# The last expert chunk summed through a choice matrix instead of a store and a gather, in a fused transformer layer on one core

**Profile.** The page is one execution under the profiler, slowest core; times in us unless marked ns, Lnnn a source line. Parts: engine busy times, 40 slices in busy tenths (PEclk is TensorE's granted clock), DMA queues, the critical chain, the costliest instruction groups (busy, mean ns, idle before and its releaser), DMA issues.

```text
span 1028.7 us, 13148 instructions
## 1 busy us (share of the span) xinstructions
PE 982.3 (95%) x4584; PEld 791.8 (77%) x4584; DVE 847.5 (82%) x772; ACT 582.1 (57%) x486; POOL 135.0 (13%) x166
## 2 busy tenths in 40 slices
PE   5999999999999989899999999999999999999885
PEld 5778888777777856788888888888888888888752
DVE  5898748388873568899999999999999999999956
ACT  1343221267762234677777777777777777777700
POOL 3012200221223422000000000000000000000012
PEclk9999999999999979999999999999999999999988
DMA  9999935645535158999999999999999999999525
GB/s 329 341 353 407 410 124 126 244 123 164 164 123 194 56 163 294 344 403 388 391 389 401 386 385 379 402 389 383 378 413 391 390 377 413 393 380 388 231 86 200
DMA packets 93837, 316.20 MB, mean 307 GB/s; under 512 B 7408, under 2 KB 7504, under 8 KB 93808
## 3 DMA queue, kind: packets, MB, share of 16 engines
q1 hardware_dynamic: 82720, 280.54, 72.9%
q0 software_dynamic: 7392, 25.80, 6.8%
q10 hardware_dynamic: 3696, 9.48, 2.3%
HBM read 290.08 MB, written 25.72 MB: 307 GB/s over the span
## 4 chain that ended last, share of the span: by engine, by line
PE 86%; DVE 7%; DMA 3%; issue 2%; ACT 1%; POOL 0%; SPq 0%; DVEq 0%; POOLq 0%; ACTq 0%
PE ps L1051 73%; PE ps L1384 3%; DMA RAW_f<-in_w_mod_dram 1%; PE ps L1236 1%; PE ps L1193 1%; PE ps L1324 1%; PE ps L1065 1%; PE ps L1223 1%; PE ps L1203 1%; PE ps L1035 1%; PE ps L1181 1%; PE ps L1170 1%; PE ps L1221 1%; DMA RAW_f<-expert_rows,dest 1%; DVE stats L1740 0%
## 5 line engine op out<-in xcount | busy, mean ns | idle before, releaser
L1051 PE MATMUL ps<-SPLIT_f32r,RE_f32r 128*128 128x512 f32 x2576 | 610.9, 391 | 6.5 <-DVE RE_f32r L1923 6.5
L1051 PEld LDWEIGHTS ps<-SPLIT_f32r,RE_f32r 128*128 128x128 f32 x2576 | 482.4, 188 | 106.9 <-issue 6.3
L1904 DVE TENSOR_TENSOR SPLIT_f32r<-RAW_f,SPLIT_f32r 128x2048 fp32r<-128x2048 f32 x204 | 464.2, 2290 | 47.8 <-ACT SPLIT_f32r L917 44.5
L917 ACT ACTIVATE SPLIT_f32r<-RAW_f 128x2048 fp32r<-128x2048 f32 x204 | 391.3, 1920 | 155.1 <-PE ps L1051 154.5
L1051 PE MATMUL ps<-RA_f32r,SPLIT_f32r 128*128 128x512 f32 x320 | 102.3, 397 | 2.1 <-DVE RE_f32r L1528 2.1
L1051 PEld LDWEIGHTS ps<-RA_f32r,SPLIT_f32r 128*128 128x128 f32 x320 | 61.2, 191 | 15.1 <-issue 2.1
L679 POOL COPY row_now<-row_idx 128x1 int32 (+1 forms) x17 | 8.2, 480 | 474.8 <-PE ps L1384 474.8
L1051 PE MATMUL ps<-RE_f32r,SPLIT_f32r 128*128 128x512 f32 x160 | 63.2, 395 | 0.0
L1501 DVE TENSOR_TENSOR SPLIT_f32r<-RAW_f,SPLIT_f32r 128x2048 fp32r<-128x2048 f32 x14 | 32.1, 2290 | 22.3 <-ACT SPLIT_f32r L738 21.5
L946 ACT ACTIVATE RE_f32r<-ps 128x1024 fp32r<-128x1024 f32 x35 | 35.5, 1015 | 20.2 <-PE ps L1384 20.2
L738 ACT ACTIVATE SPLIT_f32r<-RAW_f 128x2048 fp32r<-128x2048 f32 x14 | 26.6, 1910 | 35.1 <-DMA RAW_f<-in_w_in_dram 17.6
(11 more groups left out here) (259 smaller groups left out, 943.6 us busy)
## 6 DMA issues: line engine op xcount, KB each, us to landing
RAW_f<-in_w_gate_dram SPq DMA_DIRECT2D x68, 1024.0 KB, 7.2
RAW_f<-in_w_up_dram SPq DMA_DIRECT2D x68, 1024.0 KB, 7.5
RAW_f<-in_w_down_dram SPq DMA_DIRECT2D x68, 1024.0 KB, 7.1
RAW_f<-in_w_mod_dram SPq DMA_DIRECT2D x24, 1024.0 KB, 11.9
RAW_f<-in_w_in_dram SPq DMA_DIRECT2D x14, 1024.0 KB, 11.0
RQ_f32r<-qk_rows SPq DMA_DIRECT2D x40, 256.0 KB, 4.1
expert_rows<-RA_f ACTq DMA_DIRECT2D x18, 512.0 KB, 6.7
qk_rows<-RQ_f32r POOLq DMA_DIRECT2D x32, 256.0 KB, 6.5
```

Source lines behind the costliest of these rows:

```text
L917: act.activation(split_piece(n0 % SPLIT_SLOTS, 0), raw_piece(n0 % RAW_SLOTS), ACT.Copy).then_inc(S["split_h"], 1)
L1051: ins = pe.matmul(out, lhs[a], rhs[b], start=first and n == 0, stop=last and n == 2)
L1904: dve.tensor_tensor(split_piece(n0 % SPLIT_SLOTS, 1), raw_piece(n0 % RAW_SLOTS), as_f32(split_piece(n0 % SPLIT_SLOTS, 0)), ALU.subtract).t ...
```

**Starting point.**

| | before |
|---|---|
| time, median of 3 runs | 1031.88 us (1030.14 to 1032.0) |
| the profiled execution: its time, its span | 1030.43 us, 1028.7 us |
| busy PE / DVE / ACT / POOL | 95% / 82% / 57% / 13% |
| last matmuls on expert weights end | 992.2 us from the start |
| first block's sum complete on PE | 1005.75 us |
| last operation on DVE ends | 1025.53 us |
| the two statistics operations of a block, together | 1.29 us |

**Task.**

```python
def grouped_moe(h, w_router, b_router, w_gate, w_up, w_down):
    ...                                   # h: (512, 1024), 16 experts, two of them for each token
    xs = h[row_tok].reshape(n_blocks, EXPERT_BLOCK, D)        # blocks of 128 rows, one expert each
    def expert_block(args):
        xb, e = args
        return (jax.nn.silu(xb @ w_gate[e]) * (xb @ w_up[e])) @ w_down[e]
    yb = lax.map(expert_block, (xs, block_e)).reshape(P, D)
    y_assign = yb[dest] * sorted_w[:, None].astype(h.dtype)
    return jax.ops.segment_sum(y_assign, sorted_tok, num_segments=T)

    ...                                   # in reference(), after the attention sub-layer:
    x = layer_norm(DEEPNORM_ALPHA * x + (1.0 + g_a) * y, ln1_g[l], ln1_b[l])
    u = x * (1.0 + sc_f) + sh_f
    y = grouped_moe(u.reshape(B * S, D), w_router, b_router, w_gate[l], w_up[l], w_down[l]).reshape(B, S, D)
    x = layer_norm(DEEPNORM_ALPHA * x + (1.0 + g_f) * y, ln2_g[l], ln2_b[l])
```

**Patch.** The last chunk's output rows are no longer stored and gathered. For each block of tokens VectorE builds a matrix that holds a token's gate weight in the column of the row that it takes from the last chunk (`choice`), TensorE turns it between the last down pieces, and ScalarE copies it out (`choice_T`); `rows_out` then goes from the on-chip memory through `choice_T` into the sum. The table's spare rows that are cleared now include the last chunk's, and the gathers wait for the store of the chunk before. VectorE adds the gathered rows of blocks 0 to 2 to `resid` itself; block 3 keeps the diagonal matrices. In the last chunk the hidden rows are turned and split before the last piece is split. The normed input is made in turns 0 to 4 of the chunk loop, which are unrolled for it, between two low halves. The order of the last layer norm's steps changes. A renaming of two pairs of semaphores is left out of the diff.

```diff
@@ -256,8 +256,7 @@
 
         rows_in, h_tok, rows_out = (RA[:, n * D:(n + 1) * D] for n in range(3))
 
-        pair_diag = [[RA[:, 3 * D + (k * TB + b) * P:3 * D + (k * TB + b + 1) * P] for b in range(TB)]
-                     for k in range(2)]
+        pair_diag = [RG[:, 1536 + k * P:1536 + (k + 1) * P] for k in range(2)]
         silu, gf_row = (RQ[:, n * D:(n + 1) * D] for n in range(2))
 
         def re_part(n):
...
@@ -286,6 +285,8 @@
         gscore, ghot, gtie = (rt(TB * GROUPS) for _ in range(3))
         picked = rt(2 * TB * E)
         rout = RV[:, 0:512]
+
+        choice, choice_2, choice_T = RG[:, 0:512], RG[:, 1024:1536], RG[:, 512:1024]
 
 
         ident = sb("ident", [P, P])
...
@@ -588,8 +589,8 @@
             for n in range(4):
                 pool.wait_ge(spilled[n], 4 * 32)
             step(pool.memset(zeros, 0.0))
-            pool.dma_start(result_dram[(E + 1) * FC:, :].rearrange("(p q) (h n) -> p (q h) n", p=P, n=512),
-                           zeros.unsqueeze(1).broadcast_to([P, 2 * (MAX_CHUNKS - E), 512])
+            pool.dma_start(result_dram[E * FC:, :].rearrange("(p q) (h n) -> p (q h) n", p=P, n=512),
+                           zeros.unsqueeze(1).broadcast_to([P, 2 * (MAX_CHUNKS - E + 1), 512])
                            ).then_inc(S["spare_cleared"], 16)
 
             pool.wait_ge(S["unit_done"], UNITS)
...
@@ -697,7 +698,7 @@
                 next_rows(i + 3)
 
 
-            pool.wait_ge(S["rows_stored"], 16 * last + 48)
+            pool.wait_ge(S["rows_stored"], 16 * last + 32)
             pool.wait_ge(S["split_l"], CHUNK_PIECES * last + CHUNK_PIECES)
             pool.sem_inc(S["gather_go"], 1)
             for b in range(TB):
...
@@ -977,11 +978,13 @@
             turn(0, 2)
             with act.Fori(0, last - 1) as n:
                 turn(n + 1, 0)
-            for j in range(DN_PIECES):
+            for j in range(DN_PIECES - 1):
                 high(last, j)
             turned_high(S["h_up"], last + 1, HH, S["hT_high"])
+            high(last, DN_PIECES - 1)
             store_rows(bass.ds(last * FC, FC), last + 1)
-            store_rows(bass.ds(last * FC + FC, FC), last + 2)
+            act.wait_ge(S["sel_up"], 1)
+            act.activation(choice_T, ps[:, 6, :], ACT.Copy).then_inc(S["sel_ready"], 1)
 
 
         @block.tensor
...
@@ -1420,22 +1423,30 @@
             split = pe.snap(CHUNK_PIECES * last + GU_PIECES + 1)
             for j in range(DN_PIECES):
                 down(split + j, j)
-
-
-            pe.wait_ge(S["x1_ready"], 1)
-            pe.wait_ge(S["pair_diag_ready"], 1)
+                if j == 2:
+                    pe.wait_ge(S["sel_made"], 1)
+                    for b in range(TB):
+                        ins = pe.transpose(ps[:, 6, b * P:(b + 1) * P], choice[:, b * P:(b + 1) * P], ident[:])
+                    ins.then_inc(S["sel_up"], 1)
+
             for b in range(TB):
-                if b == TB - 1:
-                    pe.wait_ge(S["y_out"], last + 2)
+                if b < 3:
+                    pe.wait_ge(S["acc_ready"], b + 1)
                 for half in range(2):
                     pe.matmul(ps[:, FIN_BANK[b] + half, :], ident[:], resid[:, b, half * 512:(half + 1) * 512],
                               start=True, stop=False)
-            for b in range(TB):
-                for k in range(2):
-                    pe.wait_ge(back_landed[2 * b + k], 16)
-                    for half in range(2):
-                        ins = pe.matmul(ps[:, FIN_BANK[b] + half, :], pair_diag[k][b],
-                                        back[k][b][:, half * 512:(half + 1) * 512], start=False, stop=(k == 1))
+                if b == 3:
+                    for k in range(2):
+                        pe.wait_ge(back_landed[2 * b + k], 16)
+                        for half in range(2):
+                            pe.matmul(ps[:, FIN_BANK[b] + half, :], pair_diag[k],
+                                      back[k][b][:, half * 512:(half + 1) * 512], start=False, stop=False)
+                if b == 0:
+                    pe.wait_ge(S["y_out"], last + 2)
+                    pe.wait_ge(S["sel_ready"], 1)
+                for half in range(2):
+                    ins = pe.matmul(ps[:, FIN_BANK[b] + half, :], choice_T[:, b * P:(b + 1) * P],
+                                    rows_out[:, half * 512:(half + 1) * 512], start=False, stop=True)
                 ins.then_inc(S["sum_up"], 1)
 
 
...
@@ -1904,6 +1915,11 @@
                 dve.tensor_tensor(split_piece(n0 % SPLIT_SLOTS, 1), raw_piece(n0 % RAW_SLOTS),
                                   as_f32(split_piece(n0 % SPLIT_SLOTS, 0)), ALU.subtract).then_inc(S["split_l"], 1)
 
+            step(dve.tensor_scalar(small[:, 40:41], upto[:, E - 1:E], -1.0, None, ALU.add))
+            step(dve.tensor_scalar(small[:, 24:24 + 2 * TB], chunk8, small[:, 40:41], None, ALU.is_equal))
+            step(dve.tensor_tensor(small[:, 24:24 + 2 * TB], small[:, 24:24 + 2 * TB], weights, ALU.mult))
+            dve.tensor_copy(small[:, 32:32 + 2 * TB], pos8)
+
             rest, few = rout[0:1, 128:144], rout[0:1, 144:160]
             step(dve.scalar_tensor_tensor(out=rest, in0=more[0:1, :], scalar=-float(FC), in1=count[0:1, :],
                                           op0=ALU.mult, op1=ALU.add))
...
@@ -1942,56 +1958,84 @@
             dve.wait_ge(S["gf_landed"], 16)
             last = dve.value_load(table[0:1, G_COL:G_COL + 1], min_val=E - 1, max_val=MAX_CHUNKS - 1)
 
-            def turn(i, split):
+            def first_norm_out(b, step_of):
+                step(dve.tensor_tensor(resid[:, b, :], resid[:, b, :], ln_rows[step_of],
+                                       (ALU.mult, ALU.add)[step_of]))
+
+            def turn(i, split, extra=None):
                 for j in range(split, 4):
                     low(i, j)
                 result(CHUNK_PIECES * i + GU_PIECES, 16 * i + 16)
                 turned_low(S["hT_high"], i + 1, HH, S["hT_ready"])
                 for j in range(4, CHUNK_PIECES):
                     low(i, j)
+                    if extra == 0 and j == 9:
+                        dve.wait_ge(S["lnrow_landed"], 48)
+                        dve.wait_ge(S["lnrow0_landed"], 16)
+                        dve.wait_ge(S["u2_made"], TB)
+                        step(dve.tensor_scalar(RV[:, 0:2 * D], RV[:, 0:2 * D], ALPHA, None, ALU.mult))
+                    elif extra and j in (6, 9):
+                        first_norm_out(extra - 1, (6, 9).index(j))
                 hidden(i + 2)
                 turned_low(S["xT_high"], i + 3, XH, S["xT_ready"])
 
-            turn(0, 2)
-            with dve.Fori(0, last - 1) as n:
-                turn(n + 1, 0)
-            for j in range(DN_PIECES):
+            turn(0, 2, extra=0)
+            for i in range(1, TB + 1):
+                turn(i, 0, extra=i)
+            with dve.Fori(0, last - 1 - TB) as n:
+                turn(n + 1 + TB, 0)
+            for j in range(DN_PIECES - 1):
                 low(last, j)
             result(CHUNK_PIECES * last + GU_PIECES, 16 * last + 16)
             turned_low(S["hT_high"], last + 1, HH, S["hT_ready"])
-
-            dve.wait_ge(S["lnrow_landed"], 48)
-            dve.wait_ge(S["lnrow0_landed"], 16)
-            step(dve.tensor_scalar(RV[:, 0:2 * D], RV[:, 0:2 * D], ALPHA, None, ALU.mult))
+            low(last, DN_PIECES - 1)
+
             for b in range(TB):
-                step(dve.tensor_tensor(resid[:, b, :], resid[:, b, :], ln_rows[0], ALU.mult))
-                ins = dve.tensor_tensor(resid[:, b, :], resid[:, b, :], ln_rows[1], ALU.add)
-            ins.then_inc(S["x1_ready"], 1)
+                for k in range(2):
+                    n, dst = k * TB + b, (choice, choice_2)[k][:, b * P:(b + 1) * P]
+                    step(dve.tensor_scalar(dst, iota_r, small[:, 32 + n:33 + n], small[:, 24 + n:25 + n],
+                                           ALU.is_equal, ALU.mult))
             for k in range(2):
-                for b in range(TB):
+                n = k * TB + TB - 1
+                dve.tensor_scalar(pair_diag[k], ident[:], small[:, 16 + n:17 + n], None, ALU.mult)
+            dve.tensor_tensor(choice, choice, choice_2, ALU.add).then_inc(S["sel_made"], 1)
+
+            def gather_sum(b):
+
+                for k in range(2):
                     n = k * TB + b
-                    ins = dve.tensor_scalar(pair_diag[k][b], ident[:], small[:, 16 + n:17 + n], None, ALU.mult)
-            ins.then_inc(S["pair_diag_ready"], 1)
+                    dve.wait_ge(back_landed[2 * b + k], 16)
+                    ins = dve.scalar_tensor_tensor(out=resid[:, b, :], in0=back[k][b], scalar=small[:, 16 + n:17 + n],
+                                                   in1=resid[:, b, :], op0=ALU.mult, op1=ALU.add)
+                    if k == 0:
+                        step(ins)
+                ins.then_inc(S["acc_ready"], 1)
+
+            gather_sum(0)
+            gather_sum(1)
```

(39 more changed lines are left out.)

**After the run.** Faster: a run takes 1.0% less time than it did.

| | before | after |
|---|---|---|
| time, median | 1031.72 us (4 runs, 1030.14 to 1032.0) | 1021.09 us (4 runs, 1020.63 to 1021.9) |
| ratio to before, 95% interval | | 0.9895 [0.9877, 0.9914] |
| profiled execution: its time, its span | 1030.43, 1028.7 us | 1021.9, 1020.2 us |
| busy PE / DVE / ACT / POOL | 95 / 82 / 57 / 13% | 96 / 84 / 57 / 14% |
| last hidden rows turned (T) | 973.4 us | 975.1 us |

The gain is 10.6 us by the medians, 8.5 us between the two profiled executions. The second is smaller because that execution of the new kernel reached T 1.65 us later, in 48 small router matmuls that both kernels share (told further down); from T on it is 10.15 us shorter.

A forecast was written before the change was run, and what follows sets the result against it. TensorE bounds the kernel up to the last chunk, then a chain of single steps. First sum at 994 to 996.5 instead of 1005.75, then 24.1 us against 23, leaves 8 to 10 us gain: 1023.3 us, 8 in 10 between 1020.3 and 1027.0.

The forecast's parts named there:

- The last products start 2.6 us earlier: Tail: with turned rows ahead of the last low half, the last down products start about 2.6 us earlier, near 976.6.
- The shorter idle may spare part of the products' 12.95 us: Last down products on TensorE: less idle before them may shorten their 12.95 us; no size given.
- The forecast end of the products, near 989: Tail: the last down products, with four added transposes costing about 0.5 us, end near 989.
- Gather issues take about 2 us where VectorE is busy, as in the loop: Tail gathers: eight issues take 1.25 us each in the old tail, but about 2 where VectorE is busy.
- The landing time: Tail gathers: started near 980 beside the down products, the fourth gather lands near 992.
- The first block's sum is complete at 994 to 996.5 us from the start: Tail: after VectorE's add, result and TensorE's choice product, the first sum completes at 994 to 996.5, against 1005.75.
- From the first sum to the end 24.1 us instead of 23: Kernel's end: sums 14 us, statistics and affine passes about 6.9, last store 3.2; together 24.1 against 23.
- The normed input is no gain in itself: Tail: making the normed input earlier gains nothing in itself, since it lay beside the down products.
- The normed input's 11 us of VectorE work, moved into turns 0 to 4 of the chunk loop, are absorbed: Chunk loop, turns 0 to 4: 11 us more VectorE work, expected to be absorbed by the slots.
- Routing costs up to 0.7 us: Routing: 0.7 us more work on VectorE, partly on the path.

**Why the prediction was right, and which of its steps missed.**

The main cause: the gathers of the expert rows no longer stand in line behind the last down products, the last result and its store, but run beside those products, and VectorE adds their rows while TensorE multiplies. Measured from the moment when the last hidden rows are turned, the first block's sum is complete after 21.5 us instead of 32.3. With the gathers held back until the last result was made, and all else left as in the changed kernel but for the place of that result, the kernel took 1032.22 us, no faster than before; with the same place of the result and the gathers early it took 1026.93 us. So the early gathers alone are worth 5.3 us in that order. Making the last result behind the gathered sums, which is only possible with early gathers, is worth a further 5.8 us; the profiled executions put some 2 of them down to the order and the rest to matmuls at a lower granted clock.

- *The gain was forecast as 8 to 10 us and the time as 1023.3 us.* 10.6 us and 1021.09 us were measured: the time lies in the lower part of the stated range (1020.3 to 1027.0), the gain 0.6 us above the forecast one.
- *The last products start 2.6 us earlier.* Their idle fell from 5.80 to 3.08 us, so this held. Alone it is worth little: with it and the early normed input, but the store and the gather in line, the kernel took 1030.01 us, 1.9 us less than before. In the new tail its worth stays open: put back, the kernel took 1022.74 us, with an interval that overlaps the changed kernel's.
- *The shorter idle may spare part of the products' 12.95 us.* It did not. They took 12.9 us in the profiled execution of the changed kernel, and 12.9 to 14.4 us in those of four other kernels with the same idle of 3.08 us. The forecast end of the products, near 989, had counted on about 1 us of it (976.6, 12.95 and 0.5 make 990.05). In the profiled execution of the changed kernel this cost nothing, as the last result started only 2.1 us after the products had ended: it waited for VectorE.
- *Gather issues take about 2 us where VectorE is busy, as in the loop.* This step missed. Six of the eight issues took 0.94 us, the others 1.54 and 1.15, and they followed one another every 1.24 to 1.84 us. The loop's 2 us were the wrong row to carry over: there an issue starts in the middle of a low half of 2.29 us and ends 0.8 us after that ends, while in the tail VectorE's operations on the gathered rows are 1.28 us with waits between. The landing time came out nearly right all the same (the third gather at 990.8, the fourth by 992.1, forecast 992), which is luck: errors offset each other. The first gather started at 982.43 instead of 980 (some 0.8 us late counted from the turned rows): the store that it waits for took 4.45 us to land, where the old kernel's last store took 2.65. And the third landed 5.86 us after its issue began, the first 4.4 us. The DMA engines' busy share was 0.95 from 985 to 992 us; that the transfers held each other up there is likely and was not tested.
- *The first block's sum is complete at 994 to 996.5 us from the start.* 996.6 in the profiled execution, which had reached the turned rows 1.65 us later than that of the old kernel; counted from there, it is 994.9, in the early half of that range.
- *From the first sum to the end 24.1 us instead of 23.* 23.6 instead of 23.0. The new order of the last layer norm's steps was not run alone, and this stretch as a whole did not become shorter.
- *The normed input is no gain in itself.* Moved alone, the kernel took 1031.15 us, ratio 0.9993 [0.9984, 1.0003]. What the forecast didn't say is that most of the gain depends on it: made in the tail of the changed kernel, it put the time at 1028.88 us, 7.8 us above the changed kernel, because it keeps VectorE from the gathered rows for 10 us.
- *The normed input's 11 us of VectorE work, moved into turns 0 to 4 of the chunk loop, are absorbed.* They were: VectorE worked 4.7 us more in a stretch of 90 us, and TensorE was busy for all of it, before and after.
- *Routing costs up to 0.7 us.* Of that work hardly 0.1 us shows: VectorE used to wait 0.54 us for ScalarE at that place, and now doesn't.

The late arrival of that one profiled execution is hardly an effect of the change. It comes from 48 small router matmuls, the same in both kernels, ahead of all changed work but the clearing of the table's spare rows, which begins near 189 us: 6.12 us before and 7.78 after, with a granted clock of 0.69 and of 0.50 from 360 to 365 us. In two kernels whose program is the old one up to the chunk loop (the normed input moved, alone and with the turned rows ahead) they took 5.42 and 7.45 us. In the timelines of before and then after:

```profile
357.35 6.12 PE L1324 MATMUL ps<-f_split,RA_f 128*128 128x16 f32 x48
```

```profile
357.26 7.78 PE L1327 MATMUL ps<-f_split,RA_f 128*128 128x16 f32 x48
```

**What to carry to other kernels.**

When the last step of a kernel is result, store, wait, gather, look for the part of the gather that needs only older results, start it beside the last products, and bring the newest rows in from on-chip memory by a matrix. Such a step pays in full only if the engine that then has to act has been emptied beforehand: moving the normed input was worth nothing alone (1031.15 us) and 7.8 us together with the early gathers, which without it gained only 3.0 us (1028.88 against 1031.9). Among the steps of an engine that waits, put first what is already there: with the result ahead of the gathered sums the same work took 5.8 us more, some 2 us for the order itself and the rest, by the profiled execution, for matmuls at a lower granted clock.

**What the runs showed of the hardware.**

A gather's issue on POOL that began while VectorE worked on two on-chip operands often ended 0.8 us after that operation. In the loop an issue that began 1.1 us into such an operation of 2.29 us took 2.02 us and ended 0.8 us after it; one that began later in it took 1.49 us and again ended 0.8 us after it. Not every issue was held. With eight such operations of 1.22 us back to back (the normed input put back into the tail) the issues took 0.96 us and came every 1.26 us, hardly slower than the 0.94 us every 1.25 us of the old kernel's tail; in the changed kernel's tail one that began 0.07 us into such an operation of 1.33 us took 0.94 us. The Trainium skill says, in "GPSIMD Engine Reference", section 1, that GpSimd's interfaces to the on-chip memory are shared with VectorE and contend with instructions that have two inputs there. By that rule an issue would wait for a long VectorE operation; the rows of the loop agree, and the others do not show it.

TensorE's clock fell in the tail after short idle times, and not in every kernel alike. After 1.64 us of idle four matmuls took 1.98 us in the changed kernel, with a granted clock of 1.00 from 994.6 to 996.6 us, the upper of its two levels (2.4 GHz); after 1.95 us of idle they took 3.62 us with the turned rows put back, with 0.50 from 998 to 1000 us, the lower one (1.2 GHz). The Trainium skill says, in "TensorE: Matmul & The Clock Gate", Part 1, that the throttled clock is the default, that activity releases it, and that one kernel can differ in this from run to run. The 48 router matmuls, which took 5.42, 6.12 and 7.45 us in three kernels that do not differ ahead of them, agree as far as single executions of different kernels can show it.
